# Attention: scores in three chunks in a ring of four PSUM banks, the values product in the other four

### What is the reference?

```python
def block_attention(q, k, v, scale):
...
        s = jnp.einsum("bqhgd,bkhd->bhgqk", _f32(qi), kf) * scale
        p = jax.nn.softmax(s, axis=-1)
        return jnp.einsum("bhgqk,bkhe->bqhge", p, vf)
```

### What does the change do?

- Scores use banks 0 to 3 as a ring: tile j takes three of them (`BANKS`), chunks of 512, 512 and 256 keys. The product takes banks 4 to 7, with the result of `back` in the upper half of bank 7.
- Each chunk has its own matmul, its own maximum into `part_max` and its own exponential; the negated maximum of the tile is the minimum of the three parts. A tile has three sums, which `add_totals` adds for a set.
- TensorE goes tile by tile: chunks 1 and 2 of tile j+1, chunk 0 of tile j+2; then, at the first tile of a set, the whole product of the set before (`LUMPS` has one lump), and at the last tile `back`. Chunk 0 of tile j waits for the last exponential of tile j-2; chunk c of tile j waits for exponential c-1 of tile j-1.
- VectorE and ScalarE go tile by tile in the same manner; the normalising of a set moves one set earlier.
- For shared keys, the 64 features of the third chunk lie in the upper half of the partitions instead of those of the second.

```diff
-    PV_BANKS = (2, 3, 6, 7)
-    BACK_BANK = 3
-    PV = slice(KEYS - 2 * NC, KEYS - 2 * NC + SET * SB)
+    LUMPS = [(0, KB)]
+    NL = len(LUMPS)
+    CHUNKS = [slice(0, NC), slice(NC, 2 * NC), slice(2 * NC, KEYS)]
+    NCH = len(CHUNKS)
+    BANKS = [(0, 1, 2), (3, 0, 1), (2, 3, 0), (1, 2, 3)]
+    PV_BANK = 4
+    BACK_AT = 7 * NC + NC // 2
...
-        nmax, total, inv = sb("nmax", [P, 2]), sb("total", [P, PAIR]), sb("inv", [P, SET])
+        part_max, nmax = sb("part_max", [P, 2, NCH]), sb("nmax", [P, 2])
+        total, both, inv = sb("total", [P, PAIR, NCH]), sb("both", [P, SET]), sb("inv", [P, SET])
...
-        def scores(j):
-            return acc[:, j % 2 * 4:j % 2 * 4 + 3, :].rearrange("p k n -> p (k n)")
+        def scores(j, c):
+            at = BANKS[j % SET][c] * NC
+            return acc[:, at:at + CHUNKS[c].stop - CHUNKS[c].start]
...
-                    nc.scalar.activation(probs(j), scores(j)[:, 0:KEYS], ACT.Exp, bias=nmax[:, j % 2:j % 2 + 1],
-                                         accum_out=total[:, j:j + 1]).then_inc(expd, 1)
+                    for c in range(NCH):
+                        nc.scalar.activation(probs(j)[:, CHUNKS[c]], scores(j, c), ACT.Exp, bias=nmax[:, j % 2:j % 2 + 1],
+                                             accum_out=total[:, j, c:c + 1]).then_inc(expd[c], 1)
 
...
+                def part_maximum(n, j, c):
+                    dve.wait_ge(scored[c], signals(n * PAIR + (j + 1)))
+                    mm = nc.vector.tensor_reduce(part_max[:, j % 2, c:c + 1], scores(j, c), AX.X, ALU.max, negate=True)
+                    if c == NCH - 1:
+                        mm.then_inc(part_maxed, 1)
                 def maximum(n, j):
-                    dve.wait_ge(scored, signals(n * PAIR + (j + 1)))
-                    k = j // SET
-                    if j % SET == 0 and not (isinstance(n, int) and n == 0 and k < 2):
-                        dve.wait_ge(oT_low, signals(n * SETS + (k - 1)))
-                    nc.vector.tensor_reduce(nmax[:, j % 2:j % 2 + 1], scores(j)[:, 0:KEYS], AX.X, ALU.max,
-                                            negate=True).then_inc(maxed, 1)
+                    dve.wait_ge(part_maxed, signals(n * PAIR + (j + 1)))
+                    nc.vector.tensor_reduce(nmax[:, j % 2:j % 2 + 1], part_max[:, j % 2, :], AX.X, ALU.min).then_inc(maxed, 1)
 
...
 
                 def normalise(n, k):
                     s = k // 2
...
-                def body(n, first):
-                    for k in range(SETS):
-                        maximum(n, k * SET)
-                        maximum(n, k * SET + 1)
-                        if not (first and k == 0):
-                            m, before_k = before(n, k, 1)
-                            turn(m, before_k * SET + SET - 1)
-                        if not (first and k < 2):
-                            normalise(*before(n, k, 2))
-                        maximum(n, k * SET + 2)
-                        maximum(n, k * SET + 3)
-                        for u in range(SET - 1):
-                            turn(n, k * SET + u)
+                def body(n, first, last):
+                    for j in range(PAIR):
+                        k, u = divmod(j, SET)
+                        closing = u == SET - 1 and not (first and k == 0)
+                        if j + 1 < PAIR or not last:
+                            part_maximum(*at_tile(n, j + 1), 1)
+                            part_maximum(*at_tile(n, j + 1), 2)
+                            maximum(*at_tile(n, j + 1))
+                        if closing:
+                            add_totals(*set_before(n, k))
+                        turn(n, j)
+                        if closing:
+                            invert(*set_before(n, k))
+                        if j + 2 < PAIR or not last:
+                            part_maximum(*at_tile(n, j + 2), 0)
+                        if closing:
+                            normalise(*set_before(n, k))
...
-                def score(n, j, shared):
-                    s, t = j // TT % 2, j % TT
...
+                    shared = here if j < PAIR else following
...
+                    at = n * PAIR + j if isinstance(n, int) else None
+                    if t == 0 and c == 0:
                         pe.wait_ge(head_in[s], signals(n * (16 * QK_LOADS) + 16 * QK_LOADS))
-                    if not (first and j < 2):
-                        pe.wait_ge(expd, signals(n * PAIR + (j - 1)))
-                    low, high = (slice(0, HD), slice(HD, 2 * HD)) if shared else (slice(0, QD), slice(0, QD))
-                    def part(e, a, z):
-                        return nc.tensor.matmul(scores(j)[:, a:z], qT[e, s, cols], kT[e, s, a:z], start=True, stop=True)
-                    part(low, 0, NC)
-                    part(high, NC, 2 * NC)
-                    k = j // SET
-                    if j % SET == 1 and not (first and k < 2):
-                        pe.wait_ge(oT_high, signals(n * SETS + (k - 1)))
-                    part(low, 2 * NC, KEYS).then_inc(scored, 1)
-                def weigh(n, k, upto):
+                    if c == 0 and (at is None or at > 1):
+                        pe.wait_ge(expd[NCH - 1], signals(n * PAIR + (j - 1)))
+                    if c and (at is None or at > 0):
+                        pe.wait_ge(expd[c - 1], signals(n * PAIR + j))
+                    e = slice(0, QD) if not shared else slice(HD, 2 * HD) if c == NCH - 1 else slice(0, HD)
+                    nc.tensor.matmul(scores(j, c), qT[e, s, cols], kT[e, s, CHUNKS[c]], start=True, stop=True).then_inc(scored[c], 1)
+                def weigh(n, k, lump):
                     s = k // 2
-                    if k % 2 == 0:
-                        pe.wait_ge(v_in[s], signals(n * (16 * V_LOADS) + 16 * V_LOADS))
-                    pe.wait_ge(expd, upto)
-                    pe.wait_ge(turned, signals(n * PAIR + (k + 1) * SET))
-                    if not (isinstance(n, int) and n == 0 and k == 0):
-                        pe.wait_ge(o_done, signals(n * SETS + k))
-                    for b in range(KB):
+                    if lump == 0:
...
+                        pe.wait_ge(turned, signals(n * PAIR + (k + 1) * SET))
...
+                    for b in range(*LUMPS[lump]):
...
-                def body(n, shared, following):
+                def body(n, here, following):
                     first = isinstance(n, int) and n == 0
-                    for k in range(SETS):
-                        score(n, k * SET + 1, shared)
-                        if not (first and k < 2):
-                            back(*before(n, k, 2))
-                        score(n, k * SET + 2, shared)
-                        score(n, k * SET + 3, shared)
-                        if k + 1 < SETS:
-                            score(n, k * SET + SET, shared)
-                        elif following is not None:
-                            score(n, k * SET + SET, following)
-                        if not (first and k == 0):
-                            m, part = before(n, k, 1)
-                            weigh(m, part, signals(n * PAIR + (k + 1) * SET))
+                    for j in range(PAIR):
+                        k, u = divmod(j, SET)
+                        if j + 1 < PAIR or following is not None:
+                            score(n, j + 1, 1, here, following)
+                            score(n, j + 1, 2, here, following)
+                        if j + 2 < PAIR or following is not None:
+                            score(n, j + 2, 0, here, following)
+                        if first and k == 0:
+                            continue
+                        if u < NL:
+                            weigh(*set_before(n, k), u)
+                        elif u == SET - 1:
+                            back(*set_before(n, k))
 
```

More of the change, by code:

```diff
@@ L869, in stage_attention @@
         v = sb("v", [P, 2, KB, HD])
-        nmax, total, inv = sb("nmax", [P, 2]), sb("total", [P, PAIR]), sb("inv", [P, SET])
+        part_max, nmax = sb("part_max", [P, 2, NCH]), sb("nmax", [P, 2])
+        total, both, inv = sb("total", [P, PAIR, NCH]), sb("both", [P, SET]), sb("inv", [P, SET])
         oT, stack = sb("oT", [P, SET, GROUPS_Q, SB]), sb("stack", [P, HD])
         o = sb("o", [P, 2, TT, HD])
-        acc = pb("acc", [P, 8, NC])
+        acc = pb("acc", [P, 8 * NC])
         def probsT(part):
@@ L882, in probs @@
             return rooms[j // 2 % 2][:, at:at + KEYS]
-        def scores(j):
-            return acc[:, j % 2 * 4:j % 2 * 4 + 3, :].rearrange("p k n -> p (k n)")
+        def scores(j, c):
+            at = BANKS[j % SET][c] * NC
+            return acc[:, at:at + CHUNKS[c].stop - CHUNKS[c].start]
         head_in, v_in = ([sem(f"{n}{s}") for s in range(2)] for n in ("head_in", "v_in"))
-        scored, maxed, expd, turned, stacked = (sem(n) for n in ("scored", "maxed", "expd", "turned", "stacked"))
-        weighted, oT_low, oT_high, backed, inverted, o_done = (
```

(164 more changed lines are left out.)

### What did one profiled run look like?

The page is one execution under the profiler, slowest core; times in us unless marked ns, Lnnn a source line. Parts: engine busy times, 40 slices in busy tenths (PEclk is TensorE's granted clock), DMA queues, the critical chain, the costliest instruction groups (busy, mean ns, idle before and its releaser), DMA issues. The chain is left out here.

```text
span 4826.4 us, 75005 instructions
## 1 busy us (share of the span) xinstructions
PE 4100.6 (85%) x28631; PEld 2103.6 (44%) x28631; DVE 1986.7 (41%) x2713; ACT 984.5 (20%) x1624; POOL 265.9 (6%) x368
## 2 busy tenths in 40 slices
PE   5799677777999998899789997786999599949995
PEld 1454355454444445777644445442333244413331
DVE  1233556554322112999834936532111333321112
ACT  0122233322111112222111135410000234110000
POOL 0100000000000000011100000000000200000001
PEclk7899789998999998999989998997999799969998
DMA  8122322223365421011150112135865511265767
GB/s 325 38 69 63 86 66 64 63 64 99 130 221 213 188 79 59 28 54 54 70 201 22 48 52 101 54 103 238 339 265 209 192 30 50 92 280 203 285 239 265
DMA packets 253650, 639.92 MB, mean 133 GB/s; under 512 B 53370, under 2 KB 131796, under 8 KB 218112
## 3 DMA queue, kind: packets, MB, share of 16 engines
q1 hardware_dynamic: 217736, 520.60, 31.1%
q0 software_dynamic: 19424, 94.01, 5.3%
q10 hardware_dynamic: 16280, 22.27, 1.3%
HBM read 1309.70 MB, written 113.53 MB: 295 GB/s over the span
## 5 line engine op out<-in xcount | busy, mean ns | idle before, releaser
L1051 PE MATMUL att_acc<-att_kT,att_qT 64*128 64x512 f32 (+3 forms) x768 | 286.9, 620 | 90.5 <-ACT hyp_early_weights L967 40.6
L1710 PE MATMUL hyp_acc<-hy_hT,hyp_early_weights 128*128 128x512 f32 x768 | 335.4, 595 | 0.0
L3585 PE MATMUL blocks_h<-moe_w,blocks_xT 128*32 128x512 f32 x2560 | 294.7, 612 | 18.0 <-DMA moe_w<-in_ex_w 17.9
L3585 PE MATMUL blocks_h<-od_hT,blocks_xT 128*32 128x512 f32 x1280 | 289.3, 605 | 22.5 <-DMA moe_w1b<-in_ex_w 17.3
L994 DVE TENSOR_REDUCE att_nmax<-att_acc 128x1 f32<-128x1280 f32 x128 | 188.4, 1488 | 265.7 <-ACT att_oT L973 200.2
L3585 PE MATMUL blocks_h<-moe_w1b,blocks_xT 128*32 128x512 f32 x1280 | 289.3, 605 | 0.0
L3607 PE MATMUL blocks_acc<-moe_w,blocks_hidT 128*32 128x512 f32 x2560 | 284.6, 596 | 3.5 <-DMA moe_w<-in_ex_w 2.2
L2365 PE MATMUL evp_acc<-ev_hT,evp_early_weights 128*128 128x512 f32 x512 | 225.5, 601 | 7.9 <-DVE evp_qkT L2506 5.6
L1051 PEld LDWEIGHTS att_acc<-att_kT,att_qT 64*128 64x128 f32 (+1 forms) x768 | 127.7, 212 | 229.4 <-issue 143.8
L1710 PEld LDWEIGHTS hyp_acc<-hy_hT,hyp_early_weights 128*128 128x128 f32 x768 | 144.9, 191 | 173.9 <-issue 173.8
L3585 PEld LDWEIGHTS blocks_h<-od_hT,blocks_xT 128*32 128x32 f32 x1280 | 76.8, 112 | 218.1 <-issue 214.2
(11 more groups left out here) (546 smaller groups left out, 6467.1 us busy)
## 6 DMA issues: line engine op xcount, KB each, us to landing
moe_w<-in_ex_w SPq DMA_DIRECT2D x640, 1024.0 KB
od_hT<-in_ex_w SPq DMA_DIRECT2D x160, 1024.0 KB
moe_w1b<-in_ex_w SPq DMA_DIRECT2D x160, 1024.0 KB
hyp_m_weights<-in_mod_w POOLq DMA_DIRECT2D x6, 8192.0 KB, 24.9
mod_weights<-in_ada_w SPq DMA_DIRECT2D x12, 2048.0 KB
att_v<-scratch_V SPq DMA_DIRECT2D x64, 320.0 KB, 5.8
scratch_y_rows<-blocks_x ACTq DMA_DIRECT2D x40, 512.0 KB, 7.7
hyp_early_weights<-in_hy_w_in SPq DMA_DIRECT2D x8, 2048.0 KB, 27.3
```

The lines of the kernel that those rows point to most:

```text
L1051: return nc.tensor.matmul(scores(j)[:, a:z], qT[e, s, cols], kT[e, s, a:z], start=True, stop=True)
L1710: mm = nc.tensor.matmul(acc[:, m % 2, half * NC:(half + 1) * NC], weights[:, ws, kt, c:c + P], hT[:, kt, half * NC:(half + 1) * NC], start ...
L3585: mm = nc.tensor.matmul(out[mine, :], xT[:, kt, mine], w[l][:, kt, :], start=(kt == 0), stop=(kt == KT - 1))
```

### How long did it take before?

| what | us |
| --- | --- |
| median of 3 runs | 4809.29 |
| lowest and highest run | 4806.35, 4810.18 |
| the profiled execution | 4828.15 |
| its span in the trace | 4826.4 |
| attention in it, first score to last normalising, start times | 520.3 to 1183.1 |
| PE busy in the whole span | 4100.6 (85%) |
| DVE busy | 1986.7 (41%) |
| ACT busy | 984.5 (20%) |

### Did it help?

The kernel now needs 1.5% more time.

The changed kernel took 4883.7 us (median of 4 runs, 4876.88 to 4886.85) against 4809.74 us before: a ratio of 1.0153, 95% interval 1.0135 to 1.017, so about 74 us slower. The forecast was 4880 us. The two traces differ by less, 4885.1 against 4826.4 us or 59 us, because the profiled execution of the kernel before took 4828.15 us, 18 us over the median of that kernel.

The account below looks back on a forecast made before the run. The prediction took the order of the work, with no engine full, to bound the attention stage. +1.6 us a set over 32 sets, about +52 us, plus 20 us for shared keys gave 4880 us, 8 in 10 between 4820 and 4940.

Parts of the forecast that it names:

- The burst of the values product: In a set on TensorE: blocks scoring, so VectorE idles about 5.4 us, no less than before.
- The wait for the copy: Before VectorE's next maximum, in banks shared by scores and product: 5.30 us idle a set, removed by separate banks.
- A tile costs VectorE 3.5 us: VectorE's work per tile after the change, with the maximum in three parts of about 1.81 us and a 0.2 us minimum.
- a set takes 20.2 us: Set of four tiles, heads with keys of their own: 14.8 us of VectorE work plus 5.4 us idle.
- 18.6 us a set before: Four tiles in the kernel before, from one copy of the values product to the next (847.82 to 866.40).
- +1.6 us: Added time per set in the attention stage, 20.2 against 18.6 us; over 32 sets about +52 us.
- VectorE's longer tile: In each tile: maximum cut in three, about 1.81 us instead of 1.49, plus about 0.2 us for the minimum.
- 20 us on top: Heads with shared keys: cheaper scores let VectorE's longer tile show more, so 20 us added to the kernel.

### Why the time was forecast rightly for the wrong reason

The main cause of the measured slowdown is TensorE's clock in the heads with shared keys, whose score matmuls run over 64 partitions. In that half of the stage the granted clock falls from 0.88 to 0.68, the scores of a tile, 1.98 us of TensorE at full clock, take 3.78 us at half clock, and a set takes 23.99 us instead of 19.46: 68 us over the half, against 74 us for the kernel. With nothing changed but the scores of those heads, taken over 96 partitions of which 32 of the keys' hold zeros, the changed kernel took 4827.6 us instead of 4883.7 at a clock of 0.96 in that half: 56 us came back. With all chunks on the lower 64 partitions instead, TensorE was busy 92% of that half, the clock stayed at 0.68, and the kernel took 4913 us.

The change touches these matmuls in two ways. It moves the upper partitions from a chunk of 512 keys to one of 256, so less runs side by side and a tile's scores take 1.98 us at full clock instead of 1.55. And it gives the stage a new order, with waits for each chunk. The kernel before, with its pair taken away, kept a clock of 0.81 and took 4862.5 us; the changed kernel with its pair taken away had 0.68 and took 4913 us. So the new order, with its waits, lowers the clock by itself where matmuls run over 64 partitions.

Point by point:

- The burst of the values product still leaves VectorE idle, forecast at about 5.4 us a set. Right, though too low: 6.38 and 7.14 us around one set of heads with keys of their own. The wait for the copy is gone and a wait for scores stands in its place.
- A tile costs VectorE 3.5 us and a set takes 20.2 us, by the forecast. Nearly right for those heads: tiles follow each other in 3.25 us, a little less than forecast, the idle time is a little more, and their sets average 20.25 us.
- Against 18.6 us a set before, so +1.6 us. This is the step that failed first. 18.6 us was the length of one set, read from one timeline and multiplied by 32. The sets of before in the same half average 20.84 us, because three of the 16 take 26 to 29 us from copy to copy. Timeline of the kernel before, such a set:

```profile
995.71 0.66 ACT L973 ACTIVATE att_oT<-att_acc 128x256 f32<-128x256 f32 x2 [9.37 <-PE att_acc L1072]
...
998.74 4.61 PE L1051 MATMUL att_acc<-att_kT,att_qT 96*128 96x512 f32 x6 [3.10 <-issue]
...
1023.16 0.66 ACT L973 ACTIVATE att_oT<-att_acc 128x256 f32<-128x256 f32 x2 [8.71 <-PE att_acc L1072]
```

  That set takes 27.45 us: TensorE stood for 3.10 us with nothing that the profile shows to wait for, and a tile behind it took 4.61 us, at half clock. Against 20.84 us the change is -0.6 us a set for these heads, not +1.6; against the 20.40 us that they average in a second trace with the old order (326.35 us for the 16) it is -0.15 us.
- Heads with shared keys have cheaper scores, so VectorE's longer tile was to show more there: 20 us on top of the +1.6 us a set, 46 us for these heads. The place was right, the mechanism and the size were not. These heads lost 68 us, 4.5 us a set, and TensorE took the time, not VectorE. The forecast took the length of a score matmul as fixed: it had no term for the pair of matmuls, part of which the change gives up, and none for the clock.
- The total of 4880 us, 4 us off, is luck: two errors cancel. 72 us were forecast for the order of the work at an unchanged clock, of which 16 us are left when the scores run over 96 partitions, and nothing for the clock, with which the other 56 us came and went.

On the clock: by the Trainium skill, "TensorE: Matmul & The Clock Gate", section "What's actually happening", a hardware block sets the clock "based on how busy the PE has been recently". The traces agree that what TensorE did just before sets it, but being busy was not enough here: with 64-partition matmuls it was busy 92% of the time at a clock of 0.68, and in the same rhythm over 96 partitions the clock was 0.96. The Trainium skill, "TensorEngine Tiling (Array Packing)", section "When to Use Tiling", counsels row tiling for a contraction of 64. The traces agree: at full clock a tile's scores took 1.55 us with two chunks of 512 keys side by side, 1.98 us with one of 512 beside one of 256, and 2.41 us with no pair.

What stays open: 16 us remain over the kernel before when the scores run over 96 partitions (4827.6 against 4811.57 us). With shared keys a set then takes 20.5 us against 19.46. Whether that is VectorE's longer tile or the pairs of matmuls that this kernel no longer has was not tried. Why the old order, with its score matmuls on 64 partitions one at a time, keeps a clock of 0.81 where the new one has 0.68 was not tried either. Nor was the new order with the second chunk of 512 keys on the upper partitions, as before, so no run shows how much of the loss the placement of that chunk would have saved.

### What carries over to other kernels?

When a change splits a product into pieces and moves them, look at which matmuls ran side by side before, and whether as much still does: what no longer does costs its time. Look also at the granted clock of each stretch, before and after, since a new order of the same matmuls can lower it, as it did here. Take the "before" of a repeated stretch from the mean over all its repeats, and by each kind of work in it, not from one that looks clean. Where matmuls over 64 partitions can't be paired, try filling the contraction with zeros up to 96: the matmul took no longer here, and the clock held.

### What did the runs show of the hardware that was not expected?

- TensorE's granted clock depended on how many partitions the score matmuls drove, with the waits and the order the same: 0.68 over the half with 64, 0.96 with 96. For the clock to hold it was enough that 32 of the 96 partitions had zeros in the keys.
- The clock fell while TensorE was at work: matmuls over 64 partitions, with idle times of 0.82 and 0.32 us between tiles, took 2.41, 2.92 and 4.63 us for three tiles of equal work behind a burst of values products.
- With the score matmuls on 64 partitions and no pair, the granted clock over that half was 0.81 in the old order of the work and 0.68 in the new.
- A score tile over 96 partitions took 2.42 us and over 64 partitions 2.41 us at full clock.
